# Hybrid diffusion step on eight cores: two weight pieces issued by ScalarE, a later fourth query block, fewer fillers, a shorter table

### What does this kernel compute?

```python
def peer(h, wq, subkeys, U, V):                 # one block of rows
    q = (xb @ wq).reshape(PEER_BLOCK, PEER_HEADS, 2, PEER_DK)
    s = jnp.einsum("nhpk,pek->nhpe", q, subkeys)
    sv, si = lax.top_k(s, PEER_TOPK)
    cand = sv[:, :, 0, :, None] + sv[:, :, 1, None, :]
    fv, fi = lax.top_k(cand.reshape(PEER_BLOCK, PEER_HEADS, -1), PEER_TOPK)
    idx = i1 * PEER_NKEYS + i2                  # i1, i2: taken from si at fi // 16 and fi % 16
    g = softmax(fv)
    act = gelu(jnp.einsum("nhed,nd->nhe", U[idx], xb))
    return jnp.einsum("nhe,nhed->nd", g * act, V[idx])

# per layer: shift, scale, gate = split(silu(cond) @ mod_w[l] + mod_b[l], 6)
#   x = x + gate * mixer(norm1(x) * (1 + scale) + shift)
#   x = x + gate2 * peer(norm2(x) * (1 + scale2) + shift2)
```

### What does the change do?

- ScalarE issues pieces 1 and 3 of the stream (the second pieces of m0.0 and m0.1), on its own queue, behind its three small loads; SyncE leaves them out.
- The weights lie in DRAM with a pitch of 20 KB per row (16 KB of them read), before 16 KB.
- The table in DRAM has 825 late columns of float32 instead of 1791. GpSimd makes the wide cosines and sines, the shift, send, pair and quarter matrices from it, and VectorE makes the bands, from the identity. GpSimd's copies into EXPAND and MASK come later in its program.
- The fourth query block: before, its matmuls, transposes and key scores stood ahead of item 5 of each layer. Now its two halves stand ahead of items 7 and 8, the transposes ahead of 9, the scores ahead of 11. The two pieces of m1.0 go behind items 9 and 12, before 6 and 10.
- Fillers: 2, 1, 1, 1 ahead of the last items, before 3, 2, 2, 2, 1.

```diff
+PITCH = PIECE + D
...
+FROM_ACT = (1, 3)
...
 TABLE = {}
 _t = 0
-for _name, _n in (("ident", P), ("row_kind", 2 * ROWS), ("pair", P), ("cos", 3 * HD), ("sin", 3 * HD), ("mask", 2),
+for _name, _n in (("ident", P), ("row_kind", 2 * ROWS), ("cos", 3 * HD // 2), ("sin", 3 * HD // 2), ("mask", 2),
                   ("token_kind", 2 * WINDOW), ("pool", 4 * ROWS),
-                  ("shift", 2 * P), ("kmask", TOPK), ("band", 2 * ROWS), ("near_band", ROWS), ("near_head", 4),
-                  ("send", P), ("group", GROUPS),
+                  ("shift", 2 * ROWS), ("of_half", 2), ("send", GROUP), ("group", GROUPS),
                   ("iota", TOPK), ("rowat", TOPK),
-                  ("quarter", 4 * ROWS)):
+                  ("quarter", ROWS), ("of_quarter", 4)):
     TABLE[_name] = (_t, _n)
     _t += _n
 TABLE_W = _t
-TABLE_EARLY = TABLE["pair"][0]
+TABLE_EARLY = TABLE["cos"][0]
+WIDE = {}
+_t = 0
+for _name, _n in (("pair", P), ("cos", 3 * HD), ("sin", 3 * HD), ("shift", 2 * P), ("kmask", TOPK), ("band", 2 * ROWS),
+                  ("near_band", ROWS), ("near_head", 4), ("of_eight", GROUP), ("send", P), ("quarter", 4 * ROWS)):
+    WIDE[_name] = (_t, _n)
+    _t += _n
+WIDE_W = _t
 
 
...
-FOURTH_AT = 5
+FOURTH_AT = {"query": 7, "turn": 9, "scores": 11}
 ROWS_AT = {1: 4, 3: 5, 5: 6}
 CONV_AT = 44
 ROW4_AT = 48
-BESIDE = [{("m1.0", 0): 6, ("m1.0", 1): 10, ("m1.1", 0): 15, ("m1.1", 1): 19, ("m0.5", 0): 24, ("m0.5", 1): 28,
+BESIDE = [{("m1.0", 0): 9, ("m1.0", 1): 12, ("m1.1", 0): 15, ("m1.1", 1): 19, ("m0.5", 0): 24, ("m0.5", 1): 28,
            ("m1.2", 0): 47},
           {("m1.5", 0): 14, ("m1.5", 1): 18}]
 TAKE_AT = [{14: "m1.0", 23: "m1.1", 32: "m0.5"}, {22: "m1.5"}]
-CLOCK_AT = {APART - 4: 3, APART - 3: 2, APART - 2: 2, APART - 1: 2, APART: 1}
+CLOCK_AT = {APART - 4: 2, APART - 3: 1, APART - 2: 1, APART - 1: 1}
...
+        def wide(name, *dims):
+            at, n = WIDE[name]
+            return view(MADE, at, *(dims or (n,)))
+
+        IDENT, PAIR, QUARTER = tab("ident"), wide("pair"), wide("quarter", 4, ROWS)
+        COS, SIN, MASKS = wide("cos", 3, HD), wide("sin", 3, HD), tab("mask")
         ROW_KIND, TOKEN_KIND = tab("row_kind", 2, ROWS), tab("token_kind", 2, WINDOW)
-        POOLA, SHIFT = tab("pool", 4, ROWS), tab("shift", 2, P)
-        KMASK, BAND, IOTA, ROWAT = tab("kmask"), tab("band"), tab("iota"), tab("rowat")
-        NEAR_BAND, NEAR_HEAD = tab("near_band"), tab("near_head")
-        SEND, OF_GROUP = tab("send"), tab("group")
+        POOLA, SHIFT = tab("pool", 4, ROWS), wide("shift", 2, P)
+        KMASK, BAND, IOTA, ROWAT = wide("kmask"), wide("band"), tab("iota"), tab("rowat")
+        NEAR_BAND, NEAR_HEAD = wide("near_band"), wide("near_head")
+        SEND, OF_GROUP, OF_EIGHT = wide("send"), tab("group"), wide("of_eight")
...
-                dst, src = piece_buffer(n), w_kv if n == PIECE0["kv"] else weights[n - (n > PIECE0["kv"]), :, :]
-                sp.dma_start(dst[:, 0:src.shape[1]], src).then_inc(ring_in[BUFFER[n]], 16)
+                if n not in FROM_ACT:
+                    dst, src = piece_buffer(n), w_kv if n == PIECE0["kv"] else weights[n - (n > PIECE0["kv"]), :, 0:PIECE]
...
-            pool.tensor_copy(EXPAND[:, 0:FULL * P].rearrange("p (a b) -> p a b", b=TOPK),
-                             PAIR[:, 0:OWN].unsqueeze(2).to_broadcast([P, OWN, TOPK])).then_inc(sem("expanded"), 1)
-            for e in range(4):
-                at = FULL * P + 2 * TOPK * e
-                pool.tensor_copy(EXPAND[:, at:at + 2 * TOPK].rearrange("p (a b) -> p a b", b=TOPK),
-                                 PAIR[:, OWN:OWN + NEAR].unsqueeze(2).to_broadcast([P, NEAR, TOPK])).then_inc(sem("expanded"), 1)
-
-            for kind, k0, n in ((1, 0, NSAMPLE), (0, NSAMPLE, NPROMPT), (1, NALL, PAST)):
-                pool.tensor_copy(MASK[:, k0:k0 + n], MASKS[:, kind:kind + 1].to_broadcast([P, n])).then_inc(sem("mask_made"), 1)
...
+            of_cos, of_sin = (tab(name, 6, HD // 4) for name in ("cos", "sin"))
+            to_cos, to_sin = (MADE[:, WIDE[name][0]:WIDE[name][0] + 3 * HD].rearrange("p (a b c) -> p a b c", b=2, c=HD // 4) for name in ("cos", "sin"))
+            pool.tensor_copy(to_cos[:, :, 0, :], of_cos).then_inc(sem("turns_made"), 1)
+            pool.tensor_copy(to_cos[:, :, 1, :], of_cos).then_inc(sem("turns_made"), 1)
+            pool.tensor_scalar(to_sin[:, :, 0, :], of_sin, -1.0, None, ALU.mult).then_inc(sem("turns_made"), 1)
+            pool.tensor_copy(to_sin[:, :, 1, :], of_sin).then_inc(sem("turns_made"), 1)
+            for kind, k0, n in ((1, 0, NSAMPLE), (0, NSAMPLE, NPROMPT), (1, NALL, PAST)):
+                pool.tensor_copy(MASK[:, k0:k0 + n], MASKS[:, kind:kind + 1].to_broadcast([P, n])).then_inc(sem("mask_made"), 1)
+            pool.tensor_tensor(PAIR.rearrange("p (a b) -> p a b", a=2), IDENT[:, 0:ROWS].unsqueeze(1).to_broadcast([P, 2, ROWS]),
+                               IDENT[:, ROWS:P].unsqueeze(1).to_broadcast([P, 2, ROWS]), ALU.add).then_inc(sem("pair_made"), 1)
+            pool.tensor_tensor(QUARTER, tab("quarter").unsqueeze(1).to_broadcast([P, 4, ROWS]),
+                               tab("of_quarter").unsqueeze(2).to_broadcast([P, 4, ROWS]), ALU.mult).then_inc(sem("wide_made"), 1)
+            for j in range(2):
+                pool.tensor_tensor(SHIFT[:, j, :].rearrange("p (a b) -> p a b", a=2), tab("shift", 2, ROWS)[:, j:j + 1, :].to_broadcast([P, 2, ROWS]),
+                                   tab("of_half").unsqueeze(2).to_broadcast([P, 2, ROWS]), ALU.mult).then_inc(sem("wide_made"), 1)
+            pool.tensor_copy(SEND.rearrange("p (a b) -> p a b", b=TOPK), tab("send").unsqueeze(2).to_broadcast([P, GROUP, TOPK]))\
+                .then_inc(sem("wide_made"), 1)
+            pool.wait_ge(sem("pair_made"), 1)
+            pool.tensor_copy(EXPAND[:, 0:FULL * P].rearrange("p (a b) -> p a b", b=TOPK),
+                             PAIR[:, 0:OWN].unsqueeze(2).to_broadcast([P, OWN, TOPK])).then_inc(sem("expanded"), 1)
+            for e in range(4):
+                at = FULL * P + 2 * TOPK * e
+                pool.tensor_copy(EXPAND[:, at:at + 2 * TOPK].rearrange("p (a b) -> p a b", b=TOPK),
...
-                    if at == FOURTH_AT:
-                        queries(3)
+                    if FOURTH_AT["query"] <= at < FOURTH_AT["query"] + 2:
+                        k0 = KH * (at - FOURTH_AT["query"])
+                        queries(3, range(k0, k0 + KH))
+                    if at == FOURTH_AT["turn"]:
                         turn_queries(3)
+                    if at == FOURTH_AT["scores"]:
                         key_scores(3)
...
+            for n in FROM_ACT:
+                act.dma_start(piece_buffer(n), weights[n, :, 0:PIECE]).then_inc(ring_in[BUFFER[n]], 16)
...
-                    if at == FOURTH_AT:
+                    if at == FOURTH_AT["turn"]:
                         queries(3)
+                    if at == FOURTH_AT["turn"] + 1:
                         turn_queries(3)
+                    if at == FOURTH_AT["scores"] + 1:
                         key_scores(3)
...
+            eight = IDENT.rearrange("p (a b) -> p a b", b=TOPK)
+            own.mark(V.tensor_reduce(KMASK, IDENT.rearrange("p (a b) -> p b a", b=TOPK), AX.X, ALU.add))
+            own.mark(V.tensor_reduce(OF_EIGHT, eight, AX.X, ALU.add))
+            own.mark(V.tensor_scalar(BAND, IDENT, 0.0, None, ALU.mult))
+            own.do(V.tensor_scalar(NEAR_BAND, IDENT[:, 0:ROWS], 0.0, None, ALU.mult))
+            V.tensor_copy(BAND[:, ROWS - GROUP:ROWS], OF_EIGHT).then_inc(sem("bands_made"), 1)
+            V.tensor_reduce(NEAR_BAND[:, OWN:OWN + NEAR], OF_EIGHT.rearrange("p (a b) -> p b a", b=NEAR), AX.X, ALU.add).then_inc(sem("bands_made"), 1)
+            own.do(V.tensor_reduce(NEAR_HEAD, OF_EIGHT.rearrange("p (a b) -> p a b", b=NEAR), AX.X, ALU.add))
...
+            dve.wait_ge(sem("turns_made"), 4)
...
-        "weights": np.stack(stream), "w_kv": columns(w_in[:, q_w:q_w + kv_w]),
+        "weights": np.pad(np.stack(stream), ((0, 0), (0, 0), (0, PITCH - PIECE))), "w_kv": columns(w_in[:, q_w:q_w + kv_w]),
```

More of the change, by code:

```diff
@@ L223, in build_step @@
         TAB = sb("TAB", [P, TABLE_W])
+        MADE = sb("MADE", [P, WIDE_W])
         PAR = sb("PAR", [2 * NVEC, HALF])
@@ L267, in tab @@
             return view(TAB, at, *(dims or (n,)))
-        IDENT, PAIR, QUARTER = tab("ident"), tab("pair"), tab("quarter", 4, ROWS)
-        COS, SIN, MASKS = tab("cos", 3, HD), tab("sin", 3, HD), tab("mask")
+        def wide(name, *dims):
[3 more added lines that the diff above has]
+        COS, SIN, MASKS = wide("cos", 3, HD), wide("sin", 3, HD), tab("mask")
         ROW_KIND, TOKEN_KIND = tab("row_kind", 2, ROWS), tab("token_kind", 2, WINDOW)
-        POOLA, SHIFT = tab("pool", 4, ROWS), tab("shift", 2, P)
-        KMASK, BAND, IOTA, ROWAT = tab("kmask"), tab("band"), tab("iota"), tab("rowat")
-        NEAR_BAND, NEAR_HEAD = tab("near_band"), tab("near_head")
```

(49 more changed lines are left out.)

### What does the profiler show before the change?

One profiled execution on the slowest core, in us unless ns is written; L12 is line 12 of the kernel. 1 busy time (PEld: TensorE's weight loads), 2 busy tenths in 40 slices (PEclk: granted clock), 3 DMA queues, 4 the chain that ended last, 5 costly groups with the idle time before them and its releaser, 6 DMA issues.

```text
span 617.8 us, 5356 instructions; the slowest of 8 cores (608.4 to 617.8 us)
## 1 busy us (share of the span) xinstructions
PE 460.6 (75%) x1869; PEld 155.9 (25%) x1869; DVE 252.7 (41%) x760; ACT 162.5 (26%) x435; POOL 114.8 (19%) x119
## 2 busy tenths in 40 slices
PE   0989989876786478677368999668778578766695
PEld 0537443443131012111001233224333212111121
DVE  1220531264742455463333322011676466663442
ACT  4121241032331322321223220101332432422232
POOL 0012000003223212322122000000124323433330
PEclk9988778786687657666555689875767756755569
DMA  8999999999999998999999999999999799999990
GB/s 273 344 331 337 341 343 342 337 343 341 333 334 337 342 343 295 320 341 341 335 343 342 329 346 330 344 344 336 327 316 317 263 333 327 332 326 339 348 354 29
DMA packets 22973, 200.45 MB, mean 324 GB/s; under 512 B 2714, under 2 KB 3322, under 8 KB 4898
## 3 DMA queue, kind: packets, MB, share of 16 engines
q0 software_dynamic: 14416, 102.77, 49.9%
q1 hardware_dynamic: 8064, 97.06, 45.6%
q10 hardware_dynamic: 466, 0.27, 0.2%
HBM read 199.78 MB, written 0.31 MB: 324 GB/s over the span
## 4 chain that ended last, share of the span: by engine, by line
DMA 40%; PE 39%; DVE 10%; ACT 6%; issue 3%; SPq 1%; POOL 0%; DVEq 0%; ACTq 0%
DMA GBUF<-peer_uv,IDX 29%; PE PS L480 10%; PE PS L796 9%; DMA GBUF<-weights 6%; DMA RINGB<-weights 5%; PE PS L686 4%; DVE GBUF L1302 3%; PE PS L573 2%; PE PS L516 2%; PE PS L738 2%; PE PS L456 2%; PE PS L591 1%; PE PS L716 1%; ACT AREA_D L967 1%; PE PS L730 1%
## 5 line engine op out<-in xcount | busy, mean ns | idle before, releaser
L796 PE MATMUL PS<-GBUF,AREA_D 128*64 128x512 f32 x392 | 154.4, 898 | 97.7 <-ACT AREA_D L967 97.4
L429 POOL DMA_INDIRECT GBUF<-peer_uv,IDX x94 | 100.6, 1071 | 426.3 <-PE PS L796 216.5
L1302 DVE CUSTOM_DVE_ANT_0 GBUF<-GBUF,AREA_A 128x1024 f32<-128x1024 f32 x64 | 77.9, 1224 | 90.3 <-DMA GBUF<-peer_uv,IDX 90.1
L796 PEld LDWEIGHTS PS<-GBUF,AREA_D 128*64 128x64 f32 x392 | 27.8, 178 | 208.8 <-ACT AREA_D L967 186.5
L965 ACT ACTIVATE GEL<-DOT 128x1 f32<-128x1 f32 x98 | 19.7, 201 | 211.4 <-DVE DOT L1302 211.4
L480 PE MATMUL PS<-RINGB,CONDX 128*64 128x512 f32 x176 | 58.8, 828 | 0.1
L967 ACT ACTIVATE AREA_D<-TAB,GEL 128x64 f32<-128x64 f32 x98 | 34.1, 348 | 3.2
L1302 DVE CUSTOM_DVE_ANT_0 GBUF<-GBUF,AREA_B 128x1024 f32<-128x1024 f32 x16 | 19.6, 1227 | 34.1 <-DMA GBUF<-peer_uv,IDX 33.8
L1302 DVE CUSTOM_DVE_ANT_0 GBUF<-GBUF,AREA_C 128x1024 f32<-128x1024 f32 x16 | 19.5, 1225 | 26.4 <-DMA GBUF<-peer_uv,IDX 26.2
L966 ACT ACTIVATE GEL<-GEL,GATE 128x1 f32<-128x1 f32 x96 | 28.3, 294 | 3.1
L480 PE MATMUL PS<-RINGB,HT 128*64 128x512 f32 x96 | 23.9, 648 | 4.9 <-DMA RINGB<-weights 4.2
(11 more groups left out here) (206 smaller groups left out, 475.5 us busy)
## 6 DMA issues: line engine op xcount, KB each, us to landing
RINGB<-weights SPq DMA_DIRECT2D x27, 2048.0 KB, 31.2
GBUF<-weights SPq DMA_DIRECT2D x14, 2048.0 KB, 26.4
AREA_A<-weights SPq DMA_DIRECT2D x3, 2048.0 KB, 18.0
AREA_A<-x_all SPq DMA_DIRECT2D x3, 512.0 KB, 7.0
GBUF<-peer_uv,IDX POOLq DMA_INDIRECT x94, 14.2
RINGB<-w_kv SPq DMA_DIRECT2D x1, 1024.0 KB, 36.7
TAB<-table SPq DMA_DIRECT2D x1, 895.5 KB, 33.1
WPOOL<-w_pool SPq DMA_DIRECT2D x1, 256.0 KB, 32.4
```

Source lines behind the costliest of these rows:

```text
L429: pool.indirect_dma_start(out=GBUF[:, i % GATHERS, :], out_offset=None, in_=peer_uv, in_offset=bass.IndirectOffsetOnAxis(ap=rows, axis=0))\
L796: ins = T.matmul(half_rows(ACC_BANK, half), WM[:, i % GATHERS, :], GBUF[:, i % GATHERS, c0:c0 + HALF], start=at == 0, stop=i == mine[-1], ...
L1302: V.tensor_tensor_reduce(out=rows, in0=rows, in1=XB[g][:, 0, :], scale=1.0, scalar=0.0, op0=ALU.mult, op1=ALU.add, accum_out=DOT[:, i % GA ...
```

### What were the times without the change?

| what | value |
|---|---|
| time, median of 3 (lowest to highest) | 622.41 us (621.84 to 624.02) |
| the profiled execution | 619.6 us, span of its slowest core 617.8 us |
| spans of the eight cores | 608.4 to 617.8 us |
| busy: TensorE, VectorE, ScalarE, GpSimd | 75%, 41%, 26%, 19% of the span |
| moved by DMA | 200.45 MB, mean 324 GB/s |
| SyncE's queue, GpSimd's gathers | 97.06 MB, 102.77 MB |
| late part of the table | 895.5 KB in one transfer |
| chain that ended last | DMA 40%, TensorE 39%, VectorE 10%, ScalarE 6% |

### What was predicted before the run?

The prediction took transfers to bound the kernel until the last gathers, then TensorE; bytes 1.5 + hole 2.5 + tail 4.7 = 8.7 us, from 622.4 to 613.7, put at 614.0 us as holes may refill elsewhere; range 609.5 to 618.5 us.

### Did it help?

Run time went down by 1.4%.

The changed kernel takes 614.91 us (613.52 to 615.05 in four runs), beside 623.21 us of the kernel before: a ratio of 0.9863, with a 95% interval of 0.9836 to 0.989. The profiled execution took 613.52 us, its cores' spans are 608.3 to 611.6 us.

What follows compares the result with a forecast made beforehand.

Steps and rivals of the forecast that it cites:

- The transfers bound the kernel, so the head counts nothing: Head and layer 0: the DMA queue stays full, so shorter steps and pieces issued by ScalarE count 0 us.
- The shorter table of constants, 1.5 us: Late table in DRAM: 1791 to 825 columns moves 0.49 MB less, at 342 GB/s a gain of 1.5 us.
- The fourth query block, 2.5 us: Layer 1, 480 to 490 us: moving the block later regains 2.5 of 3.3 us lost to a hole in transfers.
- The padded weights, 0 us: Weight stream: streamed weights move at 342 GB/s, gathers of scattered rows at 335, so the even pitch costs nothing; 0 us.
- The tail, 4.7 us: From 590 us TensorE alone sets the end; 5.7 us of fillers go, of which 4.7 us count as gain.
- The way to the other side, a clock that never rises: Tail items take 1.97 instead of 1.0 us, second queue delays head inputs: 624.5 us; slower was given 0.05.

### Why the time came out as predicted, and which steps did not

The main cause of the 8.3 us is two parts of the change: the padding of the weights in DRAM and the fewer fillers. On one chip the kernel before took 624.1 us; with nothing but the padded weights it took 621.3, with the padding and the fewer fillers 616.8, and with the whole change 615.3. So 7.4 of 8.8 us are the padding and the fillers. The prediction said 614.0 us and 614.91 were measured, but two terms of its sum were wrong in opposite directions: it counted 2.5 us for the later fourth query block, where 0.6 showed, within the scatter, and nothing for the padding, which gave 2.8 or more. That they made up for each other is luck. Some parts were taken out of the changed kernel on another chip, where the kernel before took 625.5 us; the changed kernel itself did not run there, and its companion below is the changed kernel with all weight pieces issued by SyncE, 615.1 us.

- **The transfers bound the kernel, so the head counts nothing: right, as far as the runs tell.** With all pieces issued by SyncE again the changed kernel took 615.1 us, with two of them issued by ScalarE, in two other series, 614.9 and 615.3. The change had delayed the third tile of input rows (it was read at 13.7 instead of 10.1 us on core 7) and TensorE's first transposes (19.4 instead of 15.8 us), and none of it shows in the time; the DMA engines of every core were busy for 98 to 100% of each of six stretches from 36 to 590 us. The Trainium skill, on the page "Trainium Kernel Development and Optimization", section "Key Constraints", says that queues of different engines run on the same 16 DMA engines and only save the issuer's time; this trace agrees: 4.2 MB moved to ScalarE's queue, and the total rate was 327 GB/s, before 324.
- **The shorter table of constants, 1.5 us: not contradicted, not measured alone.** The 0.49 MB that it no longer moves are 1.4 us at 342 GB/s, and what the padding and the fillers leave over is 616.8 - 615.3 = 1.5 us. That rest also holds the fourth block and ScalarE's issues, and it is hardly more than the scatter of the runs (615.2 to 617.8 and 615.0 to 615.9 us).
- **The fourth query block, 2.5 us: this step failed.** The prediction took a stretch of low transfer rate (227 GB/s from 480 to 490 us) from the slowest core and counted most of its 3.3 us as time of the kernel. In the same execution the other seven cores moved 298 to 337 GB/s there. With the block put back in its old place the changed kernel took 615.8 us, 0.6 us more than its companion, within the scatter, and no core had a hole (330 to 348 GB/s). The kernel before with the padding and the fewer fillers, where the block also stands in its old place, did have such a hole on one core (244 GB/s), but that core took 612.4 us and the slowest one 612.9. So the hole comes on single cores and not in every execution, and where it came again it did not set the end.
- **The padded weights, 0 us: this step failed.** It argued that weights at 16 KB pitch move as fast as scattered rows, 342 against 335 GB/s, so the pitch costs nothing. Padding the kernel before and nothing else took off 2.8 us (ratio 0.995, 0.9931 to 0.9969); taking the padding out of the changed kernel added about 4.2 us. Two rates that were both taken at the narrow pitch do not show what another layout gives. The reason below this is open. The DMA engines' time on the gathers (their busy share times the span, mean of eight cores) was 310.7 and 309.3 us in two traces with the narrow pitch against 306.2 to 306.8 us in seven with the wide one, but 306.9 us in the third narrow one, the kernel before, whose eight spans had a mean of 611.8 us where the timed executions of the later runs had 618.4 and 619.3. Nor is it settled whether the pitch or the larger tensor does it: with the narrow pitch and a tensor as large as the padded one the kernel took 616.7 us, between the two. The Trainium skill, page "DMA: Bandwidth & Descriptors", section "Latency and other measured facts", tells of slower copies at row pitches of large powers of two, from 512 KiB up, and advises to pad the pitch by a few KiB or to lay tiles out contiguously. Here a tile's rows lay end to end at a pitch of 16 KB, far below that, and padding by 4 KB still took off 2.8 us.
- **The tail, 4.7 us: right, and the reason too; the size a little less.** The prediction said that TensorE alone sets the end, so that fewer fillers pay. With the old fillers back the changed kernel took 619.1 us, 4.0 more than its companion; added to the padded kernel before, the fewer fillers took off 4.6. Fillers of 5.7 us were removed, but from the start of the last dot product to the end of the last item's matmuls the cores took 7.6 us on average before and 3.5 after, 4.1 less: in the changed kernel four of the eight cores already wait there for the gather, by 0.24 to 1.08 us.
- **The way to the other side, a clock that never rises: did not happen.** The prediction feared that with fewer fillers TensorE never gets the full clock and gives nothing back, 624.5 us together with a late head. On core 7 TensorE was busy without a break from 586.6 us on, with the matmuls that spread the final gains, two fillers and the first item, and the following items took 1.08 us each, as with the ten fillers. In a second trace of the changed kernel they took 1.28 us on the four cores of one die, with the granted clock at 0.81 from 600 to 604 us, beside 1.08 us and 1.00 on the other four. One of the cores at 0.81 was the slowest of that execution, 613.3 us, yet the execution took 615.14 us beside a median of 615.30.

The forecast of 8.4 us was thus 1.5 + 2.5 + 4.7, less a little, and the measured sum is about 1.5 (table and rest, the fourth block's 0.6 in it), 2.8 to 4.2 (padding) and 4.0 to 4.6 (fillers).

### What carries over to other kernels?

When the time is that of the slowest of eight cores, look at a stretch on all cores, and in more than one execution, before its loss goes into a sum: a hole on one core may not be there in the next, or may be made up by the end. Fillers that hold the clock are worth their place only until the data of the next item is there; compare the start of the last dot product or the end of the last gather with the end of the matmuls, and cut fillers until the chain ends in the transfer. Where a kernel is bound by memory, try the layout of every streamed tensor by a run; here neither rates nor shares of the profile before told the gain.

### What was not expected of the hardware?

Padding the rows of the weights from 16 to 20 KB, with the same bytes read, made the whole kernel before 0.5% faster, with the mean of the spans 1.9 us and the excess of the slowest core over that mean 1.4 us lower (4.1 to 2.7). The traces do not show by what. In the seven with the wide pitch the DMA engines' time on the gathers was 306.2 to 306.8 us, against 309.3 and 310.7 in two with the narrow one, but that on SyncE's and ScalarE's queues, nearly all weights, was longer (286.7 to 288.9 us against 284.6 and 285.2). The kernel before, the third narrow one, had 306.9 and 283.8 us.
